# Attention: the query/key/value projection of the next tile ahead of the scores, its gate projection behind them in three parts

### What does this kernel compute?

```python
h = _rmsnorm(x, g_pre); p = einsum('btd,dc->btc', h, w_in) + b_in
qa, ka = _rope(qa, pos), _rope(ka, pos)
s   = einsum(q, k) * ATT_SCALE;  s = where(mask, s, -inf)        # 16 meta keys + window of 128
mx  = maximum(max(s), sink);     p = exp(s - mx)
den = sum(p) + exp(sink - mx)
att = einsum(p / den, v)
y_a = att * silu(za)
```

### What was edited?

In TensorE's slot `block_a` of the next tile stands where `block_b` stood, ahead of the scores, with the row matmul inside it ahead of step 4. `block_b` follows the scores in three parts: steps 0 to 5, step 6 ahead of the fourth group's transposes, and step 7 behind them. (In the first tile of a pass it stays whole behind the first sample scores, in the last tile it stays whole behind the scores.) The query transposes wait for the first half of the rotation only. The value matmuls against `at_va` take both column halves in one, four in place of eight. VectorE makes `gate` and `normed` ahead of the masks, evicts the query projection ahead of the denominator and the gate projection at the slot's end. ScalarE's exponential of the sinks goes between the third and the fourth group's.

```diff
--- before.py
+++ after.py
@@ -318,6 +318,15 @@
     for j in range(KT):
         if between is not None:
             between(j)
+        nc.tensor.matmul(out, hi[:, j], k.w_hi[:, j, col:col + n], start=(j == 0), stop=False)
+        nc.tensor.matmul(out, hi[:, j], k.w_lo[:, j, col:col + n], start=False, stop=False)
+        last = nc.tensor.matmul(out, lo[:, j], k.w_hi[:, j, col:col + n], start=False, stop=(j == KT - 1))
+    return last
+
+
+def project_part(nc, out, hi, lo, k, col, n, steps):
+
+    for j in steps:
         nc.tensor.matmul(out, hi[:, j], k.w_hi[:, j, col:col + n], start=(j == 0), stop=False)
         nc.tensor.matmul(out, hi[:, j], k.w_lo[:, j, col:col + n], start=False, stop=False)
         last = nc.tensor.matmul(out, lo[:, j], k.w_hi[:, j, col:col + n], start=False, stop=(j == KT - 1))
@@ -1313,7 +1322,7 @@
             def slot(a, t, m, u, half):
                 last = isinstance(t, int) and t == NPT
                 tile0 = isinstance(t, int) and t == 0
-                pool_split_h(nc, k, m + 2, u, (proj_a, m + 1))
+                pool_split_h(nc, k, m + 2, u, (proj_b, m + 1))
                 if tile0 or last:
 
                     pool.wait_ge(rot_ready, 2 * m + 2)
@@ -1372,9 +1381,9 @@
                 nc.scalar.activation(qt[:, :, :], p_t[:, 0:2 * P].rearrange("p (j c) -> p j c", c=P),
                                      ACT.Copy).then_inc(qt_ready, 1)
                 if m + 2 < NT:
-                    split_made(m + 2, (proj_a, m + 1))
+                    split_made(m + 2, (proj_b, m + 1))
                 else:
-                    act_split_h(nc, k, u, h_landed(m + 2), (proj_a, m + 1))
+                    act_split_h(nc, k, u, h_landed(m + 2), (proj_b, m + 1))
                 act.wait_ge(z_ready, m + 1)
                 if not is_first(m, 1):
                     act.wait_ge(gate_ready, m)
@@ -1389,8 +1398,9 @@
                 for g in range(GRP):
                     nc.scalar.activation(sm[:, g, :], sm[:, g, :], ACT.Exp, bias=nmx[:, g:g + 1], scale=HD ** -0.5,
                                          accum_out=rs[:, g:g + 1]).then_inc(exp_ready, 1)
-                act.wait_ge(den_step, 4 * m + 1)
-                nc.scalar.activation(es[:, :], esl[:, :], ACT.Exp).then_inc(es_ready, 1)
+                    if g == GRP // 2:
+                        act.wait_ge(den_step, 4 * m + 1)
+                        nc.scalar.activation(es[:, :], esl[:, :], ACT.Exp).then_inc(es_ready, 1)
                 if a == 1:
                     scan_step(t)
                 for g in range(GRP):
@@ -1574,6 +1584,11 @@
                     sample_masks(a)
                     if a == 0:
                         normed(t + 3)
+                if a == 0 and 0 < t and t + 3 < NT:
+                    normed(t + 3)
+                dve.wait_ge(zt_ready, m + 1)
+                V.scalar_tensor_tensor(out=gate[:, :], in0=zt[:, :], scalar=1.0, in1=z[:, u], op0=ALU.add,
+                                       op1=ALU.mult).then_inc(gate_ready, 1)
                 mask = amask[:, min(t, 2), :]
                 if not is_first(m, 1):
                     dve.wait_ge(p_tr, GRP * m)
@@ -1593,13 +1608,8 @@
                 if a == 1:
                     scan_step(t)
                 if more:
-                    evict_z(an, m + 1, 1 - u)
-
-                dve.wait_ge(zt_ready, m + 1)
-                V.scalar_tensor_tensor(out=gate[:, :], in0=zt[:, :], scalar=1.0, in1=z[:, u], op0=ALU.add,
-                                       op1=ALU.mult).then_inc(gate_ready, 1)
-                if a == 0 and 0 < t and t + 3 < NT:
-                    normed(t + 3)
+                    evict_a(an, m + 1)
+                    cos_sin(0 if last else t + 1, m + 1)
                 if tile0:
                     sample_rows(a)
                 dve.wait_ge(es_ready, m + 1)
@@ -1618,8 +1628,6 @@
                                 gate[0:n_own, :].rearrange("p (g n) -> p g n", g=GRP),
                                 rden[0:n_own, :].unsqueeze(2).to_broadcast([n_own, GRP, HD]), ALU.mult).then_inc(den_step, 1)
                 if more:
-                    evict_a(an, m + 1)
-                    cos_sin(0 if last else t + 1, m + 1)
                     rotate(an, m + 1, 1 - u)
                 dve.wait_ge(gt_ready, m + 1)
                 if not is_first(m, 2):
@@ -1629,6 +1637,8 @@
                 dve.wait_ge(o_done, m + 1)
                 V.tensor_tensor(yt[:, u, :, 0:n_own], p_o[:, 0:W].rearrange("p (j n) -> p j n", j=JD)[:, :, 0:n_own],
                                 gt[:, :].rearrange("p (j n) -> p j n", j=JD)[:, :, 0:n_own], ALU.mult).then_inc(y_ready, 1)
+                if more:
+                    evict_z(an, m + 1, 1 - u)
                 if a == 1:
                     scan_rest(t)
 
@@ -1767,12 +1777,30 @@
                 w = W if a else W + GATES
                 project(nc, p_b[:, 0:w], k.h_hi[:, u], k.h_lo[:, u], k, attn_base(a) + ZC, w).then_inc(proj_b, 1)
 
-            def block_a(a, m, u, new):
+            def block_b_part(a, m, u, steps):
+
+                if 0 in steps:
+                    ready(a, m, u, z_ready)
+                w = W if a else W + GATES
+                q = project_part(nc, p_b[:, 0:w], k.h_hi[:, u], k.h_lo[:, u], k, attn_base(a) + ZC, w, steps)
+                if KT - 1 in steps:
+                    q.then_inc(proj_b, 1)
+
+            def made_row(t, m, j):
+
+                if j == KT // 2:
+                    if t:
+                        pe.wait_ge(y_ready, m)
+                    else:
+                        pe.wait_ge(h_made, t + 3)
+                    scale_row(t + 3)
+
+            def block_a(a, m, u, new, between=None):
                 if new:
                     pe.wait_ge(k.w_hi_ready, k.AT[a] + 5)
                     pe.wait_ge(k.w_lo_ready, k.AT[a] + 5)
                 ready(a, m, u, qkv_ready)
-                project(nc, p_a[:, 0:ZC], k.h_hi[:, u], k.h_lo[:, u], k, attn_base(a), ZC).then_inc(proj_a, 1)
+                project(nc, p_a[:, 0:ZC], k.h_hi[:, u], k.h_lo[:, u], k, attn_base(a), ZC, between).then_inc(proj_a, 1)
 
             def scale_row(r):
                 pe.wait_ge(diag_done, r + 1)
@@ -1843,13 +1871,14 @@
                 last = isinstance(t, int) and t == NPT
                 more = not (last and a == KVH - 1)
                 an = a + 1 if last else a
-                pe.wait_ge(rot_ready, 2 * m + 2)
+                pe.wait_ge(rot_ready, 2 * m + 1)
                 if not is_first(m, 1):
                     pe.wait_ge(kn_ready, m)
                     pe.wait_ge(smp_dve, DVE_N * (a if tile0 else a + 1))
                 for j in range(2):
                     T.transpose(p_t[:, j * P:(j + 1) * P], qr[:, u, 2 * j:2 * j + 2].rearrange("p a b c -> p (a b c)"), k.ident[:, :])
 
+                pe.wait_ge(rot_ready, 2 * m + 2)
                 T.transpose(p_t[:, 2 * P:3 * P], qr[:, u, GRP:GRP + 2].rearrange("p a b c -> p (a b c)"),
                             k.ident[:, :]).then_inc(qk_tr, 1)
                 if tile0:
@@ -1857,13 +1886,10 @@
                         pe.wait_ge(sink_ready, 2)
                     sample_keys(a, u)
                 if more:
-                    block_b(an, m + 1, 1 - u, last)
-                if a == 0 and t + 3 < NT:
-                    if t:
-                        pe.wait_ge(y_ready, m)
-                    else:
-                        pe.wait_ge(h_made, t + 3)
-                    scale_row(t + 3)
+                    block_a(an, m + 1, 1 - u, last, (lambda j: made_row(t, m, j)) if a == 0 and t + 3 < NT else None)
+                else:
+                    pe.wait_ge(qkv_ready, m + 1)
+                    mlstm_block(p_a, 0, 4, k.ml_proj_a)
                 if a == 1:
                     pe.wait_ge(y_ready, m)
                     scan_step(t)
@@ -1871,20 +1897,20 @@
                 pe.wait_ge(kt_ready, m + 1)
                 if tile0:
                     sample_scores(a)
-                else:
-                    scores(m, u, range(GRP))
-                if more:
-                    block_a(an, m + 1, 1 - u, last)
-                else:
-                    pe.wait_ge(qkv_ready, m + 1)
-                    mlstm_block(p_a, 0, 4, k.ml_proj_a)
-                if tile0:
+                    block_b(an, m + 1, 1 - u, last)
                     pe.wait_ge(smp_dve, DVE_N * a + 5)
                     scores(m, u, (0, 1))
                     sample_weights(a, m)
                     pe.wait_ge(smp_act, ACT_N * a + 6)
                     scores(m, u, (2, 3))
                     sample_values(a)
+                else:
+                    scores(m, u, range(GRP))
+                parts = () if tile0 or last else (range(0, 6), range(6, 7), range(7, KT))
+                if parts:
+                    block_b_part(an, m + 1, 1 - u, parts[0])
+                elif last and more:
+                    block_b(an, m + 1, 1 - u, True)
                 pe.wait_ge(v_ready, m + 1)
```

(15 more changed lines are left out.)

### What does the profiler show before the change?

One profiled execution on the slowest core, in us unless ns is written; L12 is line 12 of the kernel. 1 busy time (PEld: TensorE's weight loads), 2 busy tenths in 40 slices (PEclk: granted clock), 3 DMA queues, 4 the chain that ended last, 5 costly groups with the idle time before them and its releaser, 6 DMA issues. The chain is left out here.

```text
span 2929.2 us, 50247 instructions
## 1 busy us (share of the span) xinstructions
PE 2835.4 (97%) x17460; PEld 2428.3 (83%) x17460; DVE 1505.8 (51%) x3813; ACT 1026.4 (35%) x2367; POOL 1440.7 (49%) x1638
## 2 busy tenths in 40 slices
PE   6989999999999999999999999999999999999998
PEld 5888888998887888788878887888788888878887
DVE  5775665665643334433443335333555655566587
ACT  5774544544442113111221123111333323333443
POOL 3335533534443545555545545454444444457586
PEclk9999999999999999999999999999999999999999
DMA  7432222222326543544445544643637675495843
GB/s 254 128 125 95 70 66 89 78 71 78 95 61 213 196 145 123 192 173 162 158 138 194 163 144 143 228 150 120 224 130 282 217 264 199 150 339 194 316 173 129
DMA packets 206781, 473.80 MB, mean 162 GB/s; under 512 B 20930, under 2 KB 76231, under 8 KB 202676
## 3 DMA queue, kind: packets, MB, share of 16 engines
q1 hardware_dynamic: 187028, 408.86, 41.0%
q10 hardware_dynamic: 16800, 52.54, 4.9%
q0 software_dynamic: 2720, 9.32, 1.0%
HBM read 316.24 MB, written 156.38 MB: 161 GB/s over the span
## 5 line engine op out<-in xcount | busy, mean ns | idle before, releaser
L311 POOL TENSOR_TENSOR a_all<-h_raw,a_all 128x256 fp32r<-128x256 f32 x548 | 399.6, 760 | 636.8 <-issue 442.7
L321 PE MATMUL bank_first<-w_all,a_all 128*128 128x384 f32 (+1 forms) x1088 | 415.7, 382 | 2.3 <-POOL a_all L311 2.3
L323 PE MATMUL bank_first<-w_all,a_all 128*128 128x384 f32 (+1 forms) x1088 | 394.8, 363 | 0.0
L322 PE MATMUL bank_first<-w_all,a_all 128*128 128x384 f32 (+1 forms) x1088 | 394.8, 363 | 0.0
L575 ACT ACTIVATE ml_qkt<-ml_pt 128x512 f32<-128x512 f32 x68 | 40.7, 598 | 901.7 <-PE ml_pt L881 901.7
L2589 DVE TENSOR_TENSOR a_all<-sums,a_all 128x512 fp32r<-128x512 f32 x163 | 178.6, 1096 | 166.1 <-ACT a_all L2463 165.1
L321 PEld LDWEIGHTS bank_first<-w_all,a_all 128*128 128x128 f32 x1088 | 204.7, 188 | 49.6 <-issue 26.0
L700 DVE TENSOR_TENSOR ml_qk<-bank_first,bias_all 128x512 f32<-128x512 f32 x66 | 45.6, 692 | 370.7 <-ACT ml_kw L579 370.7
L323 PEld LDWEIGHTS bank_first<-w_all,a_all 128*128 128x128 f32 x1088 | 204.7, 188 | 22.3
L322 PEld LDWEIGHTS bank_first<-w_all,a_all 128*128 128x128 f32 x1088 | 204.9, 188 | 20.1
L321 PE MATMUL bank_second<-w_all,a_all 128*128 128x512 f32 x544 | 220.1, 405 | 1.0 <-issue 1.0
(11 more groups left out here) (511 smaller groups left out, 7651.2 us busy)
## 6 DMA issues: line engine op xcount, KB each, us to landing
w_split<-w_early SPq DMA_DIRECT2D x140, 512.0 KB, 3.1
h_raw<-h_t SPq DMA_DIRECT2D x121, 512.0 KB, 4.5
w_all<-w_split SPq DMA_DIRECT2D x34, 1024.0 KB, 14.4
stage<-l_chunks_in SPq DMA_DIRECT2D x45, 512.0 KB, 6.7
w_rest<-w_split SPq DMA_DIRECT2D x16, 1024.0 KB, 9.9
w_early<-w_split SPq DMA_DIRECT2D x14, 1024.0 KB, 7.3
w_plain<-l_x_t_in SPq DMA_DIRECT2D x17, 512.0 KB, 5.1
h_t<-h_raw SPq DMA_DIRECT2D x17, 512.0 KB, 5.5
```

The lines of the kernel that those rows point to most:

```text
L311: q = nc.gpsimd.tensor_tensor(k.h_lo[:, u, j:j + 2], k.h_raw[:, u, j:j + 2], k.h_hi[:, u, j:j + 2].bitcast(F32), ALU.subtract)
L321: nc.tensor.matmul(out, hi[:, j], k.w_hi[:, j, col:col + n], start=(j == 0), stop=False)
L322: nc.tensor.matmul(out, hi[:, j], k.w_lo[:, j, col:col + n], start=False, stop=False)
L323: last = nc.tensor.matmul(out, lo[:, j], k.w_hi[:, j, col:col + n], start=False, stop=(j == KT - 1))
```

### How fast was the old version?

| | |
|---|---|
| time, median of 3 runs (lowest to highest) | 2929.23 us (2925.47 to 2931.46) |
| the profiled execution's own time | 2931.0 us |
| its span in the trace | 2929.2 us |
| PE, PEld busy | 2835.4 us (97%), 2428.3 us (83%) |
| DVE, ACT, POOL busy | 1505.8, 1026.4, 1440.7 us |
| PE, DVE, ACT busy from 100 to 200 us (first pass) | 89.58, 71.68, 71.73 us |
| PE, DVE, ACT busy from 500 to 600 us (a later pass) | 99.16, 60.76, 52.09 us |
| start of the query transposes of two neighbouring tiles, first pass | 185.32 and 198.02 us |
| start of the probability transposes of two neighbouring tiles, later pass | 502.11 and 513.13 us |

### What was expected?

The prediction took the attention stage as bound by TensorE, 92% to 99% busy in its later slices; +9 us from the first pass and 0 from the rest gave 2938 us, range 2912 to 2954 us.

### What happened to the run time?

The kernel now needs 1.1% more time.

| | before | after |
|---|---|---|
| time, median (lowest to highest) | 2928.74 us (2925.47 to 2931.46), 4 runs | 2960.23 us (2957.35 to 2962.23), 4 runs |
| span of the profiled execution | 2929.2 us | 2960.1 us |
| PE busy | 2835.4 us (97%) | 2855.6 us (96%) |
| PE busy from 100 to 200 and from 200 to 300 us | 89.58, 91.96 us | 85.01, 83.91 us |
| mean granted TensorE clock | 0.993 | 0.988 |

The ratio is 1.0107, with a 95% interval of 1.009 to 1.0125: the kernel is 31 us slower. The prediction had the side right (slower, 2938 us), but the time lies outside its range of 2912 to 2954 us.

The account below looks back on a forecast made before the run.

Parts of the forecast that it names:

- The row's stall: First-pass tiles: TensorE stands 2 us for the row matmul's late diagonal; expected +0.4 to +0.9 us a tile, 6 to 12 us in all.
- the early rotation: First-pass tiles: evicting and rotating earlier removes the query transposes' wait of 1.09 us for the rotation.
- The sum over tiles of two kinds: Attention: +9 us from 14 first-pass tiles with a scaled row and 0 from 51 later-pass tiles, giving 2938 us.
- The later passes' common tile: 51 tiles of 11.0 us: savings and added waits net about 0, -0.15 to +0.15 us a tile, -8 to +8 us.
- Four value matmuls of twice the width: Later-pass tiles: four wide value matmuls in place of eight narrow ones save some 0.15 us a tile.

### Why was the prediction wrong?

**The main cause.** In a tile's slot TensorE now meets the query projection first, and that needs what comes late; the gate projection that used to cover these chains stands behind the scores. The kernel went from 2928.7 to 2960.2 us. Most of the loss lies in the first pass: by the traces its tiles lost 21.4 of the 32.7 us lost in the attention, and with that pass alone back in the old order the kernel took 2940.3 us, so 19.9 of 31.5 us came back. The largest part is a row matmul that now stands inside the query projection. Its diagonal is ready 4.86 us behind the gate transposes, 4.87 us before the change: squares, a table load of 1.28 us, square root, query copy and key copies come first. TensorE reached it 2.0 us too early in twelve tiles, which took 13.54 us in place of 12.68 us; over tiles 1 to 13 that is 10.6 us, and 1.6 us more in one tile where the clock fell at the end of this wait. With only the diagonal moved ahead of the key copies on VectorE, these tiles took 12.86 us and the kernel 2949.5 us.

**The row's stall: right, and rightly sized.** The prediction put it at 2 us against the 1.1 us that the early rotation saves, and 6 to 12 us in all; 2.0 us a tile and 10.6 us in all were measured.

**The sum over tiles of two kinds: the step that failed.** The prediction costed a common tile of the first pass (14 of them, +9 us) and one of the later passes (51, net 0) and multiplied; three of the 68 tiles stand in neither term. The forecast was 2938 us, with 2954 us as the upper end. Three losses lie in tiles that are of neither kind, and were not looked at:
- The last slot of the first pass needs the fifth part of the next weights for the query projection, and only four for the gate projection. GpSimd makes the low halves of that part's numbers in 2.96 us, and TensorE waits 3.98 us. With the clock that fell in that wait the slot takes 17.15 us in place of 11.46 us. With this slot alone in the old order it took 13.77 us and the kernel 2956.7 us; the times of these two kernels overlap within their intervals, the slots don't.
- The first tile of a pass waits for VectorE's rows of the sample sequences. They now come behind the query projection's eviction and its products with cosine and sine, and the wait is 2.20 us in place of 1.45 us, 3 us over four passes. These four tiles lost 6.7 us, the clock included.
- Two tiles at the end of the first pass gained waits for GpSimd's value copies (0.99 and 0.78 us) and for the normalised gate (0.94 and 0.95 us), and take 1.5 us more together. No run took these apart.

**The clock: not in the sum at all.** In the changed kernel's profile 53.3 us of TensorE's work in the attention lie in stretches at 1.2 GHz, 26.4 us before, worth at most 13.4 us. With the sample rows done first the waits fell by 5.7 us but the kernel by 13.4 us, to 2946.8 us, and the work at 1.2 GHz to 26.8 us. The mean granted clock was 0.993 in four of that kernel's five executions, and 0.991 or less in all 17 executions of the four kernels that wait 2.20 us in every pass. So the longer waits are shown to cost the clock as well. This also explains the later passes: they had lost 11.3 us, and with this one move they took 591.0 us, against 590.9 us before the change.

The traces of all eight kernels together show how the clock hangs on this wait. Behind or in each of the 20 waits of 2.20 us a stretch at 1.2 GHz begins, 3.4 to 13.7 us long and 7.3 us in the mean; of the eight waits of about 1.45 us five have one, 3.9 us in the mean over all eight; of the four of 0.77 us two have one, 1.8 us in the mean. Ahead of these waits stand small matmuls and transposes. The wait for the diagonal stands between two halves of a projection: where it is 2.0 us, in five traces, one or two of the twelve tiles have a stretch of 3.4 us, and in the three traces where it is 1.3 us or less none has. The Trainium skill ("TensorE: Matmul & The Clock Gate", section "What's actually happening") describes the same two levels, with activity releasing the higher one; by that, the trace agrees (0.50 in the stretches and 1.00 elsewhere). Why one wait of 1.45 us has 10.2 us behind it and another of the same length none stays open.

**The later passes' common tile: right in sum, wrong in one term.** Net 0 was forecast, within 0.15 us; it is 11.07 us against 11.02 us. Four value matmuls of twice the width in place of eight were to save 0.15 us; but all value matmuls of a tile take 1.16 us, where with the eight narrow ones they took 1.15 us. In the old order the wide ones even cost 0.2 us: 1.36 us, and a tile 11.19 us against 11.02 us, since the narrow ones of the first two groups had filled the wait for the evictions of the last two. So with the wide form in both, the new order is 0.12 us a tile shorter than the old one. The gate projection's three pieces are worth as much: with one piece a tile took 11.19 us (the kernel 2962.3 us). The new order with narrow value matmuls wasn't tried, so it isn't shown whether it would beat the 11.02 us.

**What the runs leave.** With the later passes alone in the old order the kernel took 2956.7 us, only 3.5 us less. In its trace the later passes came back by 6.5 of 11.3 us; 4.8 us are left, where the wide value matmuls stayed and took 0.2 us more in a tile. The first pass, with its program unchanged, took 1.8 us more. So the halves (19.9 and 3.5 us) don't add up to 31.5 us, and a sum to the microsecond isn't to be had: the half-clock stretches fell differently in each profile. The moves that helped, the diagonal and the sample rows, weren't tried together.

### What carries over to other kernels?

Before a consumer is moved ahead, follow the chain of each of its operands from an anchor that stays fixed, and compare that with when the engine will now arrive; the block that is moved away may have been what hid it. Do this for first, last and special tiles too: here they held 13.9 of the 32.7 us lost in the attention, which the common tiles don't show. Where TensorE gains a wait of some 2 us among small matmuls, look at the granted clock behind it, since that can cost as much as the wait.

### What did the runs show of the hardware?

Two things were not expected. A wait of TensorE that grew from 0.77 to 2.20 us cost more behind it than the wait itself: 5.7 us of waits in four tiles went together with 13.4 us of the kernel's time, and the longer the wait, the more often and the longer the clock stood at 1.2 GHz (7.3 us in the mean at 2.20 us, 1.8 us at 0.77 us). And four value matmuls of 128 columns in place of eight of 64 left the block at 1.16 us against 1.15 us; some of the 1.16 us is probably a wait, since the four matmuls ahead of them, which take part of these times, took 0.49 us in two tiles where TensorE came later and 0.62 us here.
